# A streaming-encoder layer on eight cores: scratch stores in two periods, a prologue with v and u in turn, and attention results copied out of their bank

### Which function is being tuned?

```python
def trunk_layer(x, ...):                       # x_prompt (16, 4096, 1024); x_sample (16, 16, 1024)
    h = rms_norm(x, n_pre_mix)
    z = h @ w_in                               # 1024 -> 5632
    q, k, v, zg, ga, gb = jnp.split(z, offs, axis=-1)
    a = attn_prompt(q, k, v, sinks)            # 64-query chunks, own chunk and two before, 16 heads, 4 kv heads
    u, gv = jnp.split(jax.nn.gelu(zg), 2, axis=-1)
    gv = layer_norm(gv, ln_g, ln_b)
    bm = spatial_gate(u, gv, w_s, b_s)         # u * (tril(W_s) gv + b) over 128-row chunks, 4 groups
    merged = jax.nn.sigmoid(ga) * (a @ w_attn_proj) + jax.nn.sigmoid(gb) * (bm @ w_gmlp_proj)
    x = x + rms_norm(merged @ w_out, n_post_mix)
    h2 = rms_norm(x, n_pre_ffn)
    g, up = jnp.split(h2 @ w_ffn_in, 2, axis=-1)        # 1024 -> 2 * 2816
    x = x + rms_norm((jax.nn.silu(g) * up) @ w_ffn_out, n_post_ffn)
```

### What was edited?

Seven things are changed together. Each block has a new use at which it is stored to scratch: eight blocks at the use loaded in the prologue, nine in the first period, all others one period later, so that `LAST_CAST` is 1 instead of 3. In the prologue (`PRO`), every second transpose eviction goes to VectorE; the attention result is copied from its bank to a temporary by ScalarE and multiplied there by GpSimd; the attention is planned over the gate units alone; v and u units come in turn, two row blocks and four columns at a time; the layer norm's result of row blocks 2 and 3 is written to `hst`, and the sample's to `junk`; and the multiplication by u alternates between VectorE and GpSimd. The scaling of the first norm's weights goes to VectorE, and the cache loads become an event of the plan.

```diff
--- before.py
+++ after.py
@@ -347,17 +347,18 @@
         def reg(key, f, b, n):
             f32_of[key], b16_of[key], store_use[key] = f, b, n
 
-        use_order = [(w, cb) for cb in range(2) for w in ("s_wap", "s_wgp")] + [("s_wout", 0), ("s_wout", 1)]
-        use_order += [("s_win", cb) for cb in range(3)] + [("s_wfi", cb) for cb in range(11)]
-        use_order += [("s_win", cb) for cb in range(3, 7)] + [("s_wfo", n, c) for n in range(2) for c in range(3)]
-        use_order += [("s_win", cb) for cb in range(7, 11)]
-        STORE_PERIOD = (0, 2, 1, 3, 1, 2)
-        LAST_CAST = max(STORE_PERIOD)
+        keys = [(w, cb) for w in ("s_wap", "s_wgp", "s_wout") for cb in range(2)]
+        keys += [(w, cb) for w in ("s_win", "s_wfi") for cb in range(11)]
+        keys += [("s_wfo", n, c) for n in range(2) for c in range(3)]
+        LAST_CAST = 1
+        in_prologue = {("s_win", cb) for cb in range(3, 7)} | {(w, cb) for w in ("s_wap", "s_wgp") for cb in range(2)}
+        in_first = {("s_wout", 1), ("s_win", 0), ("s_win", 2), ("s_wfi", 2), ("s_wfi", 5), ("s_wfi", 8),
+                    ("s_wfo", 0, 1), ("s_wfo", 1, 0), ("s_wfo", 1, 2)}
         src_of = {"s_win": (w_in, s_win), "s_wfi": (wfi, s_wfi), "s_wap": (wap, s_wap), "s_wgp": (wgp, s_wgp),
                   "s_wout": (wout, s_wout), "s_wfo": (wfo, s_wfo)}
-        for o, key in enumerate(use_order):
+        for key in keys:
             f, b = src_of[key[0]]
-            n = STORE_PERIOD[o % 6] + (1 if key[0] == "s_win" else 0)
+            n = 0 if key in in_prologue else (0 if key in in_first else LAST_CAST) + (1 if key[0] == "s_win" else 0)
             if key[0] == "s_wfo":
                 k0, k1 = FCH[key[2]]
                 reg(key, f[key[1], :, k0:k1, :], b[key[1], :, k0:k1, :], n)
@@ -420,6 +421,7 @@
         PX = [DVE]
         YQ = [ACT]
         TQ = [False]
+        PRO = [True]
 
         def rsqrt_op(P, out_ap, in_ap, rkeys, wkeys):
             if PX[0] == POOL:
@@ -477,8 +479,8 @@
                                                            in_=hst[0:P, b % 2, kc * 128:(kc + 1) * 128],
                                                            identity=ident[0:P, 0:P]))(kc),
                      reads=[("hst", b % 2), "ident"], writes=[("ps", pT_b)])
-            act(t["big"][:, c0:c0 + 8, b * P:(b + 1) * P], pTv[:, 0:8 * P].rearrange("p (k t) -> p k t", k=8), AF.Copy,
-                [("ps", pT_b)], BK(t, c0, c0 + 8, (b,)))
+            tcopy(DVE if PRO[0] and b % 2 else ACT, t["big"][:, c0:c0 + 8, b * P:(b + 1) * P],
+                  pTv[:, 0:8 * P].rearrange("p (k t) -> p k t", k=8), [("ps", pT_b)], BK(t, c0, c0 + 8, (b,)))
 
         def ws_unit(t, key, c0, evict):
             own = t["own"]
@@ -622,6 +624,10 @@
             tt(DVE, dv.rearrange("p (g q) -> p g q", g=4),
                banks[BD][:, 0:W].rearrange("p (g q) -> p g q", g=4), esb, ALU.add,
                [("ps", BD), "es2"], [("dent", d_i, 0), ("dent", d_i, 1)])
+            if PRO[0] and not sample:
+                ti = ntmp()
+                t["ao"][n] = ti
+                tcopy(ACT, tmpf[:, ti, :], banks[BO][:, :], [("ps", BO)], [("tmpf", ti)])
 
         def attn_recip(t, n, h):
             W = 32 if t["sample"] else 256
@@ -634,6 +640,13 @@
             NQ = 16 if sample else 128
             dv = dent[:, n % 2, 0:W]
             a_out = t["big"][:, C_Q + 4 * tp:C_Q + 4 * tp + 4, b * NQ:(b + 1) * NQ]
+            if n in t["ao"]:
+                ti = t["ao"][n]
+                tt(POOL, a_out, tmpf[:, ti, :].rearrange("p (g q) -> p g q", g=4),
+                   dv.rearrange("p (g q) -> p g q", g=4), ALU.mult,
+                   [("tmpf", ti), ("dent", n % 2, 0), ("dent", n % 2, 1)],
+                   BK(t, C_Q + 4 * tp, C_Q + 4 * tp + 4, (b,)))
+                return
             tt(DVE, a_out, banks[BO][:, 0:W].rearrange("p (g q) -> p g q", g=4),
                dv.rearrange("p (g q) -> p g q", g=4), ALU.mult,
                [("ps", BO), ("dent", n % 2, 0), ("dent", n % 2, 1)],
@@ -697,6 +710,14 @@
                     [("gvf", b % 2, hh)])
             return fn, (own, ("s_win", 5 + hh))
 
+        def gn_of(t, b):
+            g = b % 2
+            if t["sample"]:
+                return junk[:, :], ["junk", "junk"]
+            if t["own"] == 0 and b >= 2:
+                return hst[:, g, :], [("hst", g)] * 2
+            return gvn[:, g, :], [("gvn", g, 0), ("gvn", g, 1)]
+
         def ln_a(t, b):
             P, g = t["P"], b % 2
             c = stat(16)
@@ -718,14 +739,13 @@
                 gk = [("gvf", g, hh)]
                 stt_op(DVE, gvf[0:P, g, cs], gvf[0:P, g, cs], stt[0:P, c + 12:c + 13], lng[0:P, cs], ALU.subtract,
                        ALU.mult, gk + [("st", c + 12), "lng"], gk)
-                dst, dk = (gvf, gk) if t["sample"] else (gvn, [("gvn", g, hh)])
-                stt_op(DVE, dst[0:P, g, cs], gvf[0:P, g, cs], stt[0:P, c + 15:c + 16], lnb[0:P, cs], ALU.mult,
+                nv, nk = gn_of(t, b)
+                dst, dk = (gvf[0:P, g, cs], gk) if t["sample"] else (nv[0:P, cs], [nk[hh]])
+                stt_op(DVE, dst, gvf[0:P, g, cs], stt[0:P, c + 15:c + 16], lnb[0:P, cs], ALU.mult,
                        ALU.add, gk + [("st", c + 15), "lnb"], dk)
             if t["sample"]:
                 m.dma(YQ[0], "st_gs", gs[:, :], gvf[0:P, g, :], reads=[("gvf", g, 0), ("gvf", g, 1)])
-                for hh in range(2):
-                    cs = slice(hh * 512, (hh + 1) * 512)
-                    tcopy(DVE, gvn[0:P, g, cs], gvf[0:P, g, cs], [("gvf", g, hh)], [("gvn", g, hh)])
+                tcopy(DVE, nv[0:P, :], gvf[0:P, g, :], [("gvf", g, 0), ("gvf", g, 1)], [nk[0]])
 
         def spatial(t, b, half):
             P, g, sample = t["P"], b % 2, t["sample"]
@@ -734,8 +754,9 @@
             nj, j0 = len(jr), jr[0]
             for jj, j in enumerate(jr):
                 o = banks[b_][:, jj * P:(jj + 1) * P]
-                lhs = gvn[0:P, g, j * 128:(j + 1) * 128]
-                rk = [("gvn", g, j // 4)]
+                nv, nk = gn_of(t, b)
+                lhs = nv[0:P, j * 128:(j + 1) * 128]
+                rk = [nk[j // 4]]
                 if sample:
                     mm(b_, o, lhs, WmT16[0:P, j // 2, :], True, False, rk + ["WmT16"])
                     mm(b_, o, ones[0:1, 0:128], bs16[0:1, j // 2, :], False, True, ["ones", "bs16"])
@@ -752,7 +773,8 @@
                pv.rearrange("p (g k t) -> p g k t", g=2, k=2),
                bsB[:, 2 * half:2 * half + 2, :].unsqueeze(2).to_broadcast([128, 2, 2, 128]), ALU.add,
                [("ps", b_), "bsB"], [("tmpf", ti)])
-            tt(PX[0], uv, tmpf[:, ti, :].rearrange("p (j t) -> p j t", j=nj), uv, ALU.mult, [("tmpf", ti)] + uk, uk)
+            px = DVE if PRO[0] and b % 2 else PX[0]
+            tt(px, uv, tmpf[:, ti, :].rearrange("p (j t) -> p j t", j=nj), uv, ALU.mult, [("tmpf", ti)] + uk, uk)
 
         def plan_ln(t, b, t0, sp=0.0):
             sp = max(sp, t0 + 6.0)
@@ -941,7 +963,7 @@
         smp = dict(sample=True, P=32, NB=1, N=32, bl=(0,), xs=[4], first=False, last=False, big=bigs, bk="BS", last_prompt=False)
         for i, t in enumerate(tiles + [smp]):
             t["own"] = i % NT
-            for k in ("r", "ln", "wb", "sq", "fb"):
+            for k in ("r", "ln", "wb", "sq", "fb", "ao"):
                 t[k] = {}
 
         for b in range(4):
@@ -967,11 +989,12 @@
                                              compare_op=ALU.is_ge, fill=0.0, base=0, channel_multiplier=-1),
              reads=["tri"], writes=["tri"])
         memset(DVE, PT[:], 0.0, [("PT", i) for i in range(8)])
-        act(gS[:, 0, :], gS[:, 0, :], AF.Copy, [("gS", 0)], [("gS", 0)], scale=32.0)
         m.fence([POOL], [k for b in range(4) for k in xk(b)])
-        for s_ in range(2):
-            m.dma(POOL, ("c_ck", s_), ckb[:, s_, :], ck[s_, :, :], writes=[("ckb", s_)])
-            m.dma(POOL, ("c_cv", s_), Vc[:, s_, :], cv[s_, :, :], writes=[("Vc", s_)])
+
+        def load_cache():
+            for s_ in range(2):
+                m.dma(POOL, ("c_ck", s_), ckb[:, s_, :], ck[s_, :, :], writes=[("ckb", s_)])
+                m.dma(POOL, ("c_cv", s_), Vc[:, s_, :], cv[s_, :, :], writes=[("Vc", s_)])
 
         wst = gvf[:, 0, 0:512].rearrange("p (g t) -> p g t", g=4)
         w16 = gvf[0:32, 0, 512:640].rearrange("p (g t) -> p g t", g=4)
@@ -1031,6 +1054,8 @@
         SC = 0.45
 
         t = tiles[0]
+        ev(0.0, load_cache)
+        ev(2.2, lambda: ts(DVE, gS[:, 0, :], gS[:, 0, :], 32.0, None, ALU.mult, None, [("gS", 0)], [("gS", 0)]))
         e_n = plan_norm(t, 0, C_H, 0.0, 1.5)
         e_n = max(e_n, plan_norm(smp, 0, C_H, 6.0, 1.5))
         ev(e_n, consts_a)
@@ -1054,22 +1079,30 @@
         both(gate_units(t)[0:8], gate_units(smp)[0:8], 8)
         ev(now[0], consts_b)
         both(gate_units(t)[8:], gate_units(smp)[8:], 8)
-        e_at = plan_attn(t, s0 + 0.1, 46.0, smp)
-        u_end = now[0] + 12 * UNIT + 8 * SC
-        for b in range(2):
```

(33 more changed lines are left out.)

### What did one profiled run look like?

The page is one execution under the profiler, slowest core; times in us unless marked ns, Lnnn a source line. Parts: engine busy times, 40 slices in busy tenths (PEclk is TensorE's granted clock), DMA queues, the critical chain, the costliest instruction groups (busy, mean ns, idle before and its releaser), DMA issues.

```text
span 4222.4 us, 63031 instructions; the slowest of 8 cores (4210.5 to 4222.4 us)
## 1 busy us (share of the span) xinstructions
PE 4081.1 (97%) x20672; PEld 1836.0 (43%) x20672; DVE 2029.5 (48%) x2849; ACT 1720.8 (41%) x3385; POOL 1273.3 (30%) x1294
## 2 busy tenths in 40 slices
PE   6799899999999999999999999999999999999988
PEld 3344444444444444444444444444444444444444
DVE  3555353554545545454554545445454554545332
ACT  3453352543525344352433525344252534435232
POOL 0233332332223322322332233232322332232242
PEclk9899999999999999999999999999999999999999
DMA  9487978767465463645537364553635546364422
GB/s 167 102 162 144 215 176 189 207 169 222 148 211 156 152 193 117 217 142 185 160 132 217 123 205 147 180 169 133 211 129 189 158 151 193 118 217 143 166 91 96
DMA packets 197727, 696.94 MB, mean 165 GB/s; under 512 B 105121, under 2 KB 105698, under 8 KB 127778
## 3 DMA queue, kind: packets, MB, share of 16 engines
q1 hardware_dynamic: 80258, 535.68, 36.5%
q0 software_dynamic: 21744, 125.58, 15.7%
q10 hardware_dynamic: 95408, 31.67, 4.4%
HBM read 699.88 MB, written 69.99 MB: 182 GB/s over the span
## 4 chain that ended last, share of the span: by engine, by line
PE 82%; DVE 6%; DMA 4%; issue 3%; ACT 2%; POOL 2%; DVEq 0%; ACTq 0%; SPq 0%; POOLq 0%
PE ps L310 82%; DMA big<-hst 1%; POOL stt L327 1%; DVE tmpf L338 1%; ACT junk L317 1%; DVE stt L705 1%; DVE hst L338 1%; DMA tmpf<-b_s 1%; DMA xt<-xp 1%; DVE gvn L338 1%; DVE gvf L338 1%; DVE xt L327 1%; DMA ring<-s_wap 0%; DMA ring<-wgp 0%; PE ps L476 0%
## 5 line engine op out<-in xcount | busy, mean ns | idle before, releaser
L310 PE MATMUL ps<-big,ring 128*128 128x512 bf16 x12032 | 2682.0, 381 | 7.1 <-DMA ring<-s_wap 3.6
L310 PEld LDWEIGHTS ps<-big,ring 128*128 128x128 bf16 x12032 | 1151.3, 98 | 1441.2 <-issue 118.1
L310 PE MATMUL ps<-ring,big 128*128 128x512 bf16 (+1 forms) x5376 | 1143.0, 369 | 24.7 <-POOL big L327 11.5
L327 POOL TENSOR_TENSOR big<-tmpf 128x512 bf16<-128x512 f32 x480 | 621.8, 1295 | 1664.4 <-ACT tmpf L322 1069.4
L310 PEld LDWEIGHTS ps<-ring,big 128*128 128x128 bf16 x5376 | 518.4, 98 | 587.6 <-issue 44.4
L315 ACT ACTIVATE big<-ps 128x512 bf16<-128x512 f32 (+1 forms) x552 | 341.8, 627 | 621.6 <-PE ps L310 452.8
L338 DVE SCALAR_TENSOR_TENSOR tmpf<-tmpf,ps 128x512 f32<-128x512 f32 x352 | 241.9, 687 | 608.6 <-ACT tmpf L315 608.6
L315 ACT ACTIVATE y<-ps 64x256 bf16<-64x256 f32 (+3 forms) x1024 | 488.6, 478 | 56.6 <-PE ps L310 3.0
L629 DVE RECIPROCAL dent<-dent 128x256 f32<-128x256 f32 (+1 forms) x264 | 441.2, 1692 | 9.2 <-DVE dent L327 0.5
L338 DVE SCALAR_TENSOR_TENSOR tmpf<-big,ps 128x512 f32<-128x512 bf16 x256 | 175.4, 686 | 535.6 <-PE ps L310 533.9
L327 POOL TENSOR_TENSOR stt<-stt,negh 128x1 f32<-128x1 f32 x320 | 226.7, 710 | 605.0 <-DVE stt L331 443.1
(11 more groups left out here) (94 smaller groups left out, 1550.4 us busy)
## 6 DMA issues: line engine op xcount, KB each, us to landing
ring<-s_wfi SPq DMA_DIRECT2D x148, 1024.0 KB, 6.0
ring<-s_win SPq DMA_DIRECT2D x138, 1024.0 KB, 5.9
ring<-s_wfo SPq DMA_DIRECT2D x54, 1024.0 KB, 4.9
ring<-w_in POOLq DMA_DIRECT2D x38, 1024.0 KB, 13.7
xt<-xp SPq DMA_DIRECT2D x64, 512.0 KB, 12.1
ring<-s_wap SPq DMA_DIRECT2D x29, 1024.0 KB, 10.7
ring<-wfi POOLq DMA_DIRECT2D x28, 1024.0 KB, 10.0
ring<-s_wout SPq DMA_DIRECT2D x27, 1024.0 KB, 6.4
```

The lines of the kernel that those rows point to most:

```text
L310: m.op(PE, lambda e: e.matmul(out, lhsT=lhsT, rhs=rhs, start=start, stop=stop), reads=reads, writes=[("ps", b)])
L327: m.op(eng, lambda e: e.tensor_tensor(out=out, in0=in0, in1=in1, op=op), reads=reads, writes=writes)
```

### How fast was the old version?

| | before |
|---|---|
| times of three runs | 4227.88, 4430.7, 4873.92 us |
| the profiled execution's own time | 4223.91 us |
| span of the slowest core | 4222.4 us |
| TensorE busy | 4081.1 us (97%) |
| VectorE, ScalarE, GpSimd busy | 48%, 41%, 30% |
| HBM read, written | 699.88 MB, 69.99 MB |
| spans of the eight cores | 4210.5 to 4222.4 us |

### What did the forecast say?

In the prologue, after the first loads, the prediction took TensorE to be bound by neither its own work nor transfers, but by waits, with ScalarE a limit; 18 + 2 + 10 + 3 = 33 us off 4228 gives 4195 us, range 4165 to 4232.

### Did it help?

New time over old: 0.9908, so faster.

The changed kernel takes 4188.69 us in the median of five runs (4181.05 to 4198.08). Against the kernel before it is faster by 0.9%: the ratio is 0.9908, with a 95% interval of 0.9884 to 0.9932. The profiled execution took 4190.12 us, and its spans are 4170.9 to 4188.6 us.

A forecast was written before the change was run, and what follows sets the result against it.

The forecast's parts named there:

- the term for less traffic: Casting loads and stores end after the second period instead of the fourth; less traffic alone gives some 2 us.
- The term for the transposes: Two more periods give 64 transposes each to DMA: 10 us of TensorE, plus about 3 us of waits for hst.
- The term for the prologue: In the prologue, 18 of the 46 us of TensorE idle time and clock loss from 40 to 191 us are taken back.
- ScalarE stayed a limit: In the prologue's attention, ScalarE needs some 5.6 us in each of eight steps, more than the 34.6 us planned for all.
- The other side: Second period's 17 casting loads and 17 stores crowd, ScalarE piles up in the shorter attention span; costs exceed 33 us: 4245 us.
- The rest of the run: The steady periods, three quarters of the run, are not touched by the change.

### Why was the prediction right in its total, and which step of it failed?

The forecast was 33 us off, 0.8%, at 4195 us; measured were 0.9% and 4188.69 us, inside its range of 4165 to 4232. The mean span of the profiled executions fell by 37.6 us. That the sum came out near is in part luck: one term was too small by some 10 us, another too large by 5 to 7.

**The main cause.** Most of the gain comes from when the bf16 blocks are stored, and not from the new prologue. With only the new store uses in the old kernel the mean span fell by 27.2 of the 37.6 us (ratio 0.9935, interval 0.9907 to 0.9964). It comes in two shares: the second period fell from 270.3 to 259.7 us, and the third and fourth together from 518.4 to 504.0 us.

**The step that failed: the term for less traffic, forecast 2 us.** The prediction took TensorE's waits for weights, 5.8 us in all, as the whole price of the transfers. In the third and fourth periods that was about right: with the transposes still on TensorE there, they took 1.7 us less than before. But the sum had nothing for the second period, and that fell by 10.6 us with the new store uses alone. The prediction had put the 18.4 us of waits for the normalised rows `hst` down to the transposes; 13.0 of them lay in the second period, one of them 8 us long, and they were a transfer's, one step removed. A store on SyncE's queue waited 26 to 30 us (two cores) for the casting load of its own block; three loads of the next tile's input x stood behind it, left 2 to 6 us after the period's first merge eviction, and took 22 to 33 us. When that one store was moved to an earlier use in the old kernel, the second period fell by 8.7 us, with 27 casting loads in place of 28, and the waits for `hst` there from 12.9 to 2.8 us (means of four cores). Yet a blocked queue is not the whole cause either. With the same store put back into the changed kernel it blocks the queue for 23 us as well, and the second period takes 259.0 us against 258.4: beside 18 casting loads in place of 28 the x loads take 10 to 19 us, and the last has landed 18.4 us after the first merge eviction and not 36.7. It took both, the blocked queue and the crowded transfers, to make the x late, and the new store uses remove both.

**The term for the transposes: forecast 10 + 3 us, measured 9 to 12.** Right in size. With the switch to DMA put back by two periods, the fourth period took 257.1 us against 251.0, and the third 258.3 against 255.1, together 9.2 us; the mean span over all executions rose by 12.0 us. Of the 6.1 us of the fourth period, 64 transposes at 0.61 us for eight are 4.9, and 1.2 us the waits beside them and what else the switch changes, since it also moves the output stores to another queue.

**The term for the prologue: forecast 18 us, measured 13.1.** The direction was right. The 18 were to be taken back from the idle time and the loss by the clock after 40 us. In the means of the eight cores the idle time from 40 us to the first merge fell from 30.8 to 21.3 us, and the loss by the clock (busy time times what the granted clock lacks of 1) from about 13.7 to 11.9: 11 us and not 18. The rest came mostly from a part that the prediction did not count: the first weight matmul starts at 26.4 us instead of 31.3. By the timelines, the sums of squares of the first norm used to stand on ScalarE behind a table load (1.28 us) and the scaling of the norm's weights (1.06 us), which waited until 13.6 us for these weights; that scaling is now a 0.69 us operation of VectorE. No run isolates it.

The copy of the attention result out of its bank is what the prologue rests on: without it the first merge came at 191.6 us, as late as in the old kernel (191.1), although the start was 4.9 us earlier. With the old order of v and u it came at 183.1 us, so the new order is worth 5.1 us. The prediction had let it hide most of the layer norm's waits, which were 9.7 us in the old kernel (6.4 and 3.3) and are 12.5 us with the old order in the new one. It does hide them, but costs a wait of its own of 4.7 us: a store on ScalarE's queue that waits for the sample's layer norm now holds up the evictions of u. ScalarE stayed a limit as forecast: the waits for its exponentials are 8.4 us before and 8.5 after. These parts do not add up to 13.1, and need not, as the copy also makes the shorter attention span pay. The second engine for the transpose evictions, the separate places for the layer norm's results and the alternating product with u were not run alone.

**The other side** did not come. The second period has 17 stores and 17 casting loads, and takes 258.4 us, 0.8 us more than the first.

**The rest of the run.** The periods from the fifth on were said not to change, and took 2758.8 us against 2758.9.

### What carries over to other kernels?

- A wait for a compute engine may be a transfer's. Follow the long ones back through the chain: here 8 us of TensorE led over VectorE, ScalarE, an x load and a store to a casting load of a weight block, and the waits for weights showed none of it.
- A store that waits on a queue holds up what stands behind it: here three x loads for 26 to 30 us on SyncE, and evictions for 6.8 us on ScalarE. Put such a store where nothing that is soon due follows. Whether the block costs anything also depends on how long the loads behind it then take: the same block cost 8.7 us with 28 casting loads in the period and nothing that can be seen with 18.
- Before shortening the span in which a stage is planned, free what it holds: without the copy out of the attention bank the shorter span lengthened the waits for that bank from 8.0 to 12.6 us (means of eight cores), and the prologue took as long as before.

### What did the runs show of the hardware that was not expected?

**The issue of a DMA transpose takes time on ScalarE's queue.** In the changed kernel the median issue of a period takes 1.2 to 1.9 us on every core, and the longest 4.4. The timeline of ScalarE on core 0 of the changed kernel (start, length, operation, and in brackets the idle time before and what ended it):

```profile
709.40 4.08 ACTq L140 DMA_TRANSPOSE big<-hst  x1
713.58 1.06 ACT L317 ACTIVATE junk<-xt 128x1024 bf16<-128x1024 f32 x1 [6.89 <-issue]
```

The Trainium skill, "PSUM — Partial Sum Buffer", section "Engine vs sequencer instructions", says that ScalarE's queue is strictly first in, first out. The rows agree: the activation behind the issue starts 0.1 us after the issue ends.

**A transpose that lands late can stop TensorE, over three engines.** In the third period, the first with DMA transposes in the changed kernel, core 0 took 266 us, core 7 262 us, and the six others 252 to 254 us. On cores 0 and 7 two transposes of that period took 15.1 to 16.7 us from issue to landing; on the six others none took more than 12.3, and in later periods the median is 5.5 to 5.9 us. The normalised rows `hst` have two buffers, so the one that a transpose still reads is not free for the next rows: VectorE waited 14.4 and 11.8 us for that on cores 0 and 7, and 3.9 to 6.7 us on the six others. With the one store put back, core 6 had 277 us, and two transposes of 22.4 and 31.8 us. There the chain can be read off (start, length, operation, and in brackets the idle time before and what ended it; the rows are of VectorE, ScalarE's queue, ScalarE and TensorE):

```profile
758.72 1.28 DVE L338 SCALAR_TENSOR_TENSOR hst<-xt,stt,gS 128x1024 bf16<-128x1024 f32 x1 [14.70 <-DMA big<-hst]
760.08 1.92 ACTq L140 DMA_TRANSPOSE big<-hst  x1
762.10 1.08 ACT L315 ACTIVATE big<-ps 128x512 bf16<-128x512 f32 x2 [8.61 <-issue]
762.84 3.57 PE L310 MATMUL ps<-ring,big 128*128 128x256 bf16 x16 [7.97 <-ACT big L315]
```

VectorE waits for the transpose before, the next transpose waits on ScalarE's queue for VectorE, an eviction stands behind it, and TensorE waits for its bank. It is the blocked queue of the second period once more, on another engine. The length of the issues does not explain it: one took 10.46 us on that core, and TensorE ran on beside it. Why the transposes land late on some cores and not on others is open. With the transposes two periods later, the four cores that can be compared had 257 to 259 us in the third period, so the earlier switch gained 3.1 us there against 6.1 in the fourth.
